# Gate projections behind the scores, norm weight in the K/V weights, query tables that hold q_norm_a, and weights in 16 KB pieces

### What does this kernel compute?

```python
def encoder_layer(h, ...):
    u = rms_norm(h, norm_w) @ w_in
    qa, ka, va, za, qb, kb, vb, zb = jnp.split(u, split_points(), axis=-1)
    qa = apply_axial_rope(rms_norm(qa, q_norm_a), rope_tabs)   # 8 heads
    ka = apply_axial_rope(rms_norm(ka, k_norm_a), rope_tabs)   # 2 heads
    ya = global_gqa(qa, ka, va) * silu(za)                     # all keys
    qb, kb = rms_norm(qb, q_norm_b), rms_norm(kb, k_norm_b)    # 8 heads
    yb = neighbourhood_attention(qb, kb, vb, rpb) * silu(zb)   # 8 x 16 window and the meta tokens, with a bias
    y = jnp.concatenate([ya, yb], axis=-1) @ w_out
    return h + y
```

### What does the change do?

- `battn` pulls the K, V and Q projections of the next pair spread over its 16 score steps (`2 * n + 8` of them) and two pulls after them; the eight gate projections come in a row after the scores. The fourth pair's scores pull nothing, as before, but its score and probability buffers lie elsewhere (`SB3`, `PTB3`), the value tiles of heads A are placed in another order (`vpos`), and the waits of the K/V stage's first 13 tiles, of its input loads' statistics and of its rotary tables point to counts from before the fourth pair.
- The host lays the weights out so that each partition of a `ws` load is one run of 16 KB (before: 16 runs of 1 KB), and `wkv` likewise.
- `wkv` of the prompt is multiplied by `norm_w` once; its K/V tiles are then evicted from the transpose by a plain copy. The sample's K/V stage keeps the product in the eviction.
- The rotary tables of the queries of heads A are loaded at once (`QR`) and multiplied by `q_norm_a`; GpSimd then makes two sine products and the cosine product of each tile straight from `wk`, and VectorE only adds and scales. For the keys the four sine products become two of twice the size.
- The bias table `rpbt` is loaded after the seventh input rows, its maximum is taken after the first pair's projection, and ScalarE and TensorE do not wait for the set-up on VectorE any more.

```diff
+def vpos(seq, c):
+
+    return (c + 51) % 64 if c < seq["nk"] else 64
...
-    def battn(seq, hp, gen):
+    def battn(seq, hp, gen, inside, after):
...
-        for _ in pipe(items, [(0, bs), (0, badd), (0, bexp), (1, bpv), (1, bfin)]):
-            for _ in range(3):
+        done = 0
+        for n, _ in enumerate(pipe(items, [(0, bs), (0, badd), (0, bexp), (1, bpv), (1, bfin)])):
+            want = min(inside, (n + 1) * inside // 16)
+            for _ in range(want - done):
                 next(gen, None)
+            done = want
+        for _ in range(after):
+            next(gen, None)
         free["sc"][hp % 2], free["pv"][hp % 2] = P.get("sc"), P.get("pv")
...
-        P.add("ones_a", {"pv_at": P.get("pv")})
         items = []
         for t in range(nk + 1):
-            it = {"t": t, "np": 128 if t < nk else 16, "what": "qk", "g": 1, "dst": "KAT", "tag": seq["tag"], "rope": (seq["tag"], t)}
-            if t == nk:
+            it = {"t": t, "np": 128 if t < nk else 16, "what": "qk", "g": 1, "dst": "KAT", "tag": seq["tag"], "rope": (seq["tag"], t), "vt": vpos(seq, t)}
+            if t == nk and seq["tag"] == "p":
+                it.update(src=("p", META), slot=10 + t % 2, plain=True)
+            elif t == nk:
                 it["slot"] = META
             elif seq["tag"] == "p":
-                it.update(src=("xall", t), slot=10 + t % 2)
+                it.update(src=("xall", t), slot=10 + t % 2, plain=True)
             elif t < 10:
                 it["slot"] = t
             else:
-                it.update(src=("rest", t - 10), slot=10 + t % 2)
+                it.update(src=("rest", t - 10), slot=8 + t % 2)
             items.append(it)
...
+        P.add("qrope", {"tag": seq["tag"]}, gq=1)
...
-                                  "what": what, "g": 0, "rope": (seq["tag"] + "q", j) if what == "qk" else None})
-        yield from pipe(items, [(4, qtr), (0, rope), (0, pj), (1, ev), (3, qtok), (1, kst), (4, qcp)])
+                                  "what": what, "g": 0, "tag": seq["tag"], "rope": False})
+        yield from pipe(items, [(4, qtr), (0, pj), (1, ev), (3, qtok), (1, kst), (4, qcp)])
...
     for seq in SEQS:
-        if seq["tag"] == "p":
-            gen = bproj(seq, 0)
-            first = norms(seq)
-            for i, _ in enumerate(first):
+        p = seq["tag"] == "p"
+        gen = bproj(seq, 0)
+        if p:
+            for i, _ in enumerate(norms(seq)):
+                if i == 6:
+                    P.add("rpb", {}, dcr=16)
                 if i >= 4:
                     next(gen)
-        else:
-            gen = bproj(seq, 0)
         bias(seq, 0)
         for _ in gen:
             pass
-        if seq["tag"] == "p":
+        if p:
             P.add("wkv", {}, dwk=16)
-        for hp in range(4):
-            gen = iter(())
-            if hp < 3:
-                bias(seq, hp + 1)
-                gen = bproj(seq, hp + 1)
-            battn(seq, hp, gen)
+            P.add("shift", {}, sh=4)
+        n = seq["slots"] + 1
+        for hp in range(3):
+            bias(seq, hp + 1)
+            gen = bproj(seq, hp + 1)
+            battn(seq, hp, gen, 2 * n + 8, 2)
             for _ in gen:
                 pass
-        for _ in kvphase(seq):
+            if p and hp == 1:
+                P.add("wsc", {}, wsc=1)
+        P.add("qrld", {"tag": seq["tag"], "row_free": P.get("proj")}, dqr=16)
+        r_free[0] = dict(P.cnt)
+        gen = kvphase(seq)
+        battn(seq, 3, iter(()), 0, 0)
+        for _ in gen:
             pass
...
+        SB3 = [place(f"SB3_{i}", [128, 768], F32, o_r + 3584 + 3072 * i) for i in range(2)]
+        PTB3 = [place(f"PTB3_{i}", [128, 768], BF16, o_r + 9728 + 1536 * i) for i in range(3)]
...
-            for gi in range(4):
-                SP.dma_start(out=gt[:, gi, :], in_=gains[gi:gi + 1, :].partition_broadcast(128)).then_inc(sem["dc"], 16)
-            SP.dma_start(out=rpbt[:], in_=rpbf[0:1, :].partition_broadcast(128)).then_inc(sem["dc"], 16)
+            SP.dma_start(out=gt[:].rearrange("p g d -> p (g d)"), in_=gains[0:1, :].partition_broadcast(128)).then_inc(sem["dc"], 16)
...
+                elif kind == "rpb":
+                    SP.dma_start(out=rpbt[:], in_=rpbf[0:1, :].partition_broadcast(128)).then_inc(sem["dcr"], 16)
+                elif kind == "qrld":
+                    sp.wait_ge("proj", s["row_free"])
+                    SP.dma_start(out=QR[s["tag"]][:], in_=ropes[s["tag"] + "q"][0:8, :, :, :].rearrange("j p a d -> p j a d")).then_inc(sem["dqr"], 16)
                 elif kind == "rope":
                     r = s["r"]
                     sp.wait_ge("qp", at("qp"))
                     sp.wait_ge("qr", at("qr"))
-                    sp.wait_ge("bex", at("bex"))
+                    sp.wait_ge("bex", s["bex_free"])
...
-                    POOL.dma_start(out=ws[s["slot"]][:], in_=w_src(s["g"])).then_inc(sem[f"dw{s['slot']}"], 16)
+                    POOL.dma_start(out=ws[s["slot"]][:].rearrange("p c n -> p (c n)"), in_=w_grp[s["g"], :, :]).then_inc(sem[f"dw{s['slot']}"], 16)
                 elif kind == "wkv":
                     po.wait_ge("xtr", at("xtr"))
-                    POOL.dma_start(out=wkv[:], in_=w_in[:, C_KV:C_KV + 512].rearrange("(c p) n -> p c n", p=128)).then_inc(sem["dwk"], 16)
+                    po.wait_ge("proj", at("proj"))
+                    POOL.dma_start(out=wkv[:].rearrange("p c n -> p (c n)"), in_=w_kv[:, :]).then_inc(sem["dwk"], 16)
                 elif kind == "bias":
...
-                elif kind == "kst" and s.get("rope"):
+                elif kind == "kst" and s["g"] == 0:
+                    k, b = s["k"] % 3, s["k"] % 2
+                    rq = QR[s["tag"]]
+                    xv = wk[k][:].rearrange("p (h a s d) -> p h a s d", h=2, a=2, s=2)
+                    ov = wt2[b][:].rearrange("p (h a s d) -> p h a s d", h=2, a=2, s=2)
+                    sv = rq[:, s["j"], 1, :].rearrange("p (a s d) -> p a s d", a=2, s=2)
+                    po.wait_ge(*s["ev"])
+                    po.wait_ge("qt", s["k"] - 1)
+                    po.wait_ge("gq", at("gq"))
+                    for h2 in range(2):
+                        POOL.tensor_tensor(out=ov[:, :, :, h2, :], in0=xv[:, :, :, 1 - h2, :],
+                                           in1=sv[:, :, h2, :].unsqueeze(1).broadcast_to([128, 2, 2, 32]), op=ALU.mult)
+                    POOL.tensor_tensor(out=heads(wt1[b][:]), in0=heads(wk[k][:]), in1=rq[:, s["j"], 0, :].unsqueeze(1).broadcast_to([128, 2, 128]),
+                                       op=ALU.mult).then_inc(sem["qp"], 1)
+                elif kind == "kst" and s["g"] == 1:
                     k, b, q0 = s["k"] % 3, s["k"] % 2, at("qp")
                     rt = rope_t[s["r"]]
                     po.wait_ge(*s["ev"])
                     po.wait_ge("qt", s["k"] - 1)
-                    po.wait_ge("bex", at("bex"))
+                    po.wait_ge("bex", s["bex_free"])
                     POOL.tensor_tensor(out=heads(wxg[b][:]), in0=heads(wk[k][:]), in1=gt[:, s["g"], :].unsqueeze(1).broadcast_to([128, 2, 128]),
                                        op=ALU.mult).then_inc(sem["qp"], 1)
                     po.wait_ge("qp", q0 + 1)
                     po.wait_ge(f"drope{s['r']}", s["rope_at"])
-                    xv = wxg[b][:].rearrange("p (a s j) -> p a s j", a=4, s=2)
-                    ov = wt2[b][:].rearrange("p (a s j) -> p a s j", a=4, s=2)
+                    xv = wxg[b][:].rearrange("p (h a s j) -> p h a s j", h=2, a=2, s=2)
+                    ov = wt2[b][:].rearrange("p (h a s j) -> p h a s j", h=2, a=2, s=2)
                     sv = rt[:, 1, :].rearrange("p (a s j) -> p a s j", a=2, s=2)
-                    for hh in range(2):
-                        for h2 in range(2):
-                            ins = POOL.tensor_tensor(out=ov[:, 2 * hh:2 * hh + 2, h2, :], in0=xv[:, 2 * hh:2 * hh + 2, 1 - h2, :],
-                                                     in1=sv[:, :, h2, :], op=ALU.mult)
+                    for h2 in range(2):
+                        ins = POOL.tensor_tensor(out=ov[:, :, :, h2, :], in0=xv[:, :, :, 1 - h2, :],
+                                                 in1=sv[:, :, h2, :].unsqueeze(1).broadcast_to([128, 2, 2, 32]), op=ALU.mult)
                     ins.then_inc(sem["qp"], 1)
-                    if s["g"] == 1:
-                        POOL.tensor_tensor(out=heads(wt1[b][:]), in0=heads(wxg[b][:]), in1=rt[:, 0, :].unsqueeze(1).broadcast_to([128, 2, 128]),
-                                           op=ALU.mult).then_inc(sem["qp"], 1)
-                        po.wait_ge("qp", q0 + 3)
-                        POOL.tensor_tensor(out=wt1[b][:], in0=wt1[b][:], in1=wt2[b][:], op=ALU.add).then_inc(sem["qp"], 1)
+                    POOL.tensor_tensor(out=heads(wt1[b][:]), in0=heads(wxg[b][:]), in1=rt[:, 0, :].unsqueeze(1).broadcast_to([128, 2, 128]),
+                                       op=ALU.mult).then_inc(sem["qp"], 1)
```

(86 more changed lines are left out.)

32 lines of the change are left out of this document (7 added, 25 removed).

### What did one profiled run look like?

The page is one execution under the profiler, slowest core; times in us unless marked ns, Lnnn a source line. Parts: engine busy times, 40 slices in busy tenths (PEclk is TensorE's granted clock), DMA queues, the critical chain, the costliest instruction groups (busy, mean ns, idle before and its releaser), DMA issues.

```text
span 2695.1 us, 59173 instructions; the slowest of 8 cores (2667.6 to 2695.1 us)
## 1 busy us (share of the span) xinstructions
PE 2309.5 (86%) x20948; PEld 1678.6 (62%) x20948; DVE 1113.6 (41%) x2225; ACT 1511.3 (56%) x3271; POOL 549.0 (20%) x973
## 2 busy tenths in 40 slices
PE   3897979589999789999999957799797778799988
PEld 2786867444444576555555535688686645585577
DVE  5643545489998630000000013334454357702222
ACT  3444454477776337999999911124444445339900
POOL 0000000068888740000000000000000038710000
PEclk9998989699999999999999978999898889999999
DMA  8673343166664551000000078865443214560079
GB/s 197 132 109 58 52 62 48 35 226 231 233 234 172 91 83 17 1 1 2 1 2 1 2 150 194 175 105 71 58 56 50 32 52 108 93 81 2 2 155 190
DMA packets 209953, 240.13 MB, mean 89 GB/s; under 512 B 9472, under 2 KB 196608, under 8 KB 196608
## 3 DMA queue, kind: packets, MB, share of 16 engines
q0 software_dynamic: 137520, 83.92, 23.8%
q1 hardware_dynamic: 53712, 135.63, 15.5%
q10 hardware_dynamic: 18432, 16.79, 1.8%
HBM read 303.44 MB, written 16.78 MB: 119 GB/s over the span
## 4 chain that ended last, share of the span: by engine, by line
PE 58%; DMA 13%; DVE 9%; issue 7%; ACT 7%; POOL 5%; DVEq 0%; ACTq 0%; SPq 0%; POOLq 0%
PE psA L822 15%; PE psB L822 14%; PE psB L872 13%; PE psA L859 10%; DMA xf<-xall 3%; DMA ws<-w_out 3%; POOL wt L558 3%; PE psA L798 2%; DVE xb L667 2%; DMA y<-ysb 2%; ACT xb L582 2%; ACT PTB L618 2%; DMA xres<-xloc_p 1%; POOL wxg L549 1%; PE psA L848 1%
## 5 line engine op out<-in xcount | busy, mean ns | idle before, releaser
L626 ACT ACTIVATE PT<-psA,negc 128x1024 bf16<-128x1024 f32 x640 | 649.9, 1186 | 7.5 <-PE psA L859 5.1
L872 PEld LDWEIGHTS psB<-VAE,PT 128*128 128x128 bf16 (+1 forms) x5248 | 316.8, 97 | 274.4 <-issue 251.6
L822 PE MATMUL psB<-ws,xnT 128*128 128x256 bf16 x3584 | 445.7, 279 | 24.8 <-ACT ZGB L612 20.2
L822 PE MATMUL psA<-ws,xnT 128*128 128x256 bf16 x3584 | 446.2, 280 | 20.1 <-ACT ZGB L612 19.7
L872 PE MATMUL psB<-VAE,PT 128*128 128x129 bf16 (+1 forms) x5248 | 407.6, 219 | 19.8 <-DVE OE L766 12.6
L822 PEld LDWEIGHTS psB<-ws,xnT 128*128 128x128 bf16 x3584 | 350.3, 100 | 77.6 <-issue 30.3
L822 PEld LDWEIGHTS psA<-ws,xnT 128*128 128x128 bf16 x3584 | 351.3, 100 | 72.7 <-issue 24.6
L859 PE MATMUL psA<-QTA,KAT 128*128 128x512 bf16 (+1 forms) x1312 | 394.5, 381 | 0.6 <-ACT OGA L612 0.6
L599 ACT ACTIVATE junk<-wk 128x128 bf16<-128x128 f32 x612 | 184.1, 301 | 259.9 <-DVE wk L695 251.9
L766 DVE COPY OE<-psB 128x516 f32<-128x516 f32 x32 | 22.3, 696 | 706.9 <-PE psB L872 706.9
L582 ACT ACTIVATE xb<-xf 128x2048 bf16<-128x2048 f32 x93 | 177.6, 1910 | 212.1 <-PE psA L798 64.8
(11 more groups left out here) (86 smaller groups left out, 2535.4 us busy)
## 6 DMA issues: line engine op xcount, KB each, us to landing
xf<-xall SPq DMA_DIRECT2D x64, 1024.0 KB, 5.6
ws<-w_in POOLq DMA_DIRECT2D x48, 1024.0 KB, 9.7
ws<-w_out POOLq DMA_DIRECT2D x16, 1024.0 KB, 15.4
y<-ysb ACTq DMA_DIRECT2D x128, 128.0 KB, 5.9
xf<-xloc_p SPq DMA_DIRECT2D x13, 1024.0 KB, 5.1
xf<-xloc_s SPq DMA_DIRECT2D x10, 1024.0 KB, 10.5
rope<-rope_p SPq DMA_DIRECT2D x65, 128.0 KB, 5.5
xres<-xloc_p SPq DMA_DIRECT2D x64, 128.0 KB, 7.0
```

Source lines behind the costliest of these rows:

```text
L626: ACTE.activation(out=PT[p][:].rearrange("p (a n) -> p a n", a=2), in_=psA[:, 2 * pr:2 * pr + 2, :], func=ACT.Exp, bias=negc[:, 0:1]).then ...
L822: ins = PE.matmul(proj_bank(pu)[:, 0:n], lhsT=lhs, rhs=w[:, c, :], start=(c == 0), stop=(c == 15))
L872: ins = PE.matmul(pso(j), lhsT=pt[:m, i * 512 + j * 128:i * 512 + (j + 1) * 128], rhs=VAE[:m, c, g, 0:129], start=(s["u"] == 0 and i == 0 ...
```

### How fast was the old version?

| what | before |
|---|---|
| time, median of 3 runs (lowest to highest) | 2691.0 us (2688.8 to 2703.7) |
| the profiled execution's own time | 2696.2 us |
| its span, slowest core (all cores) | 2695.1 us (2667.6 to 2695.1) |
| TensorE matmul busy | 2309.5 us, 86% |
| ScalarE busy | 1511.3 us, 56% |
| VectorE busy | 1113.6 us, 41% |
| GpSimd busy | 549.0 us, 20% |
| granted TensorE clock, slowest core | 0.951 |
| `ws` loads from `w_in`, 48 of 1 MB as landed, issue to landing | 9.7 us median |
| `ws` loads from `w_out`, 16 of 1 MB as landed, issue to landing | 15.4 us median |
| ScalarE table loads (25 before Silu, 26 before others) | 51 of 1.28 us |

### What was expected?

TensorE, busy 86% of the span, was taken to set the pace, with 386 us of gaps to win. Terms 30 + 28 + 20 + 15 + 9 = 102 us off 2691 gave 2589, stated as 2588 us, range 2545 to 2640.

### What happened to the run time?

New time over old: 0.9455, so faster.

| | before | after |
|---|---|---|
| median of 4 runs each (lowest to highest) | 2695.3 us (2688.8 to 2703.7) | 2549.3 us (2545.2 to 2551.7) |
| the profiled execution's own time, and its span | 2696.2 us, 2695.1 us | 2549.3 us, 2548.2 us |
| granted TensorE clock, slowest core | 0.951 | 0.965 |

The ratio is 0.9455, with a 95% interval of 0.9423 to 0.9488: 146 us, or 5.5%, faster.

A forecast was written before the change was run, and what follows sets the result against it.

The forecast's parts named there:

- The first step: Whole kernel: TensorE, busy 86% of the span, sets the pace, so only its 386 us of gaps can be won.
- the place of the gate projections: Score steps: gates in a row need two table changes a pair; 30 of 40 us of TensorE's eviction waits won.
- Query projections: Queries, both sequences: gain product, half the sine instructions and table loads leave GpSimd's chain; 28 of 51 us won.
- Weights in long pieces: Output weights, K/V weights and residual loads: 16 KB pieces instead of 1 KB shorten the waits, 20 us.
- The forecast's way to a slower kernel: Weight loads: weights arrive later than TensorE wants; 2 us at each of 64 loads gives 2717 us; slower, chance 0.03.
- K/V projection: K/V stage: VectorE's cheaper eviction and earlier first loads reach only the 10% TensorE is not busy; 15 of about 350 us.
- Start: Kernel start: VectorE, held until 19.2 us by the bias table's load, begins earlier; input loads bind next; 9 us.

### Why the prediction came out inside its range, with terms that did not

The forecast was 2588 us with a range of 2545 to 2640 us; the measured time is 2549.3 us, 4 us above the lower end of the range: 146 us less than before, where 102 us were forecast. The direction and the place of the largest gain were right. Of the five terms, one was far too small and two had no net gain behind them. The first step, that the change can only win what lies in TensorE's gaps, left something out: 31 us of the 147 us of span came from the matmuls' own time, which fell from 2309.5 to 2278.3 us, as they ran at a higher granted clock (0.951 before, 0.965 after).

**The main cause is the place of the gate projections.** This term was sized at 30 us and brought about 95 to 106 us. With only the order of the projections changed in the old kernel, it took 2600.4 and 2620.8 us, and the two stages of heads B took 94.6 us less; with the gates put back between the scores in the new kernel, it took 2650.1 and 2681.8 us, and these stages 105.9 us more. The forecast counted two table changes a pair for the new order, and that is what the kernel does (21 loads are left of 51). But it took TensorE's 39.9 us of waits for gate evictions as the whole price. The runs showed three things beside it. First, the table reloads also held back the Exps, for which TensorE waited 52.8 us before and 27.5 us after. Second, matmuls after such a gap ran slower: in one pair the granted clock was 0.93 before and 1.00 after, and over both stages of heads B the matmuls were busy 30.7 us less (793.4 to 762.7 us), beside 72.2 us less of gaps. Third, the order helps by itself: with the gates inside but evicted by Exp, so that no table changed, heads B were still 38 us longer than in the changed kernel. The two projections that are pulled ahead of each pair's transposes are 12.6 us of this; what makes the remaining 25 us was not found, only that 14 us of them are slower matmuls.

The run with the gates inside that differed only in the function of their eviction (2586.7 to 2592.6 us) puts 68.1 us on the 46 table loads that it took away, 1.48 us each; the change took away 30, about 44 us by the same price, an estimate. By the Trainium skill ("ScalarE: Activation LUTs", What ACT_TABLE_LOAD costs), a load takes about 1283 ns, and a switch of tables about 2.66 us with a drain. The trace agrees with the first figure, 1.28 us for each of the 51 loads. It does not show the second, and the measurement decides here: the load at 237.65 us began 0.01 us after the end of the Exp ahead of it, and a load taken away saved 1.48 us.

**Query projections: 28 us forecast, 39 us measured** (18.8 us in the prompt's stretch, 19.8 us in the sample's). The mechanism was right: GpSimd's chain of products and table loads was the limit. The forecast allowed too much for what would stay: TensorE was busy 40.9 of 55 us before and 49.7 of 55.4 us after. With the old products put back alone (a gain product and four sine products a tile on GpSimd, the cosine product on VectorE) the kernel took 2568.2 to 2578.4 us, and 10.7 us of the sample's gain and 8.8 us of the prompt's were lost; the rest fits the tables that are no longer loaded tile by tile (GpSimd waited 9.2 us for them in the sample's 32 tiles), which the forecast named but did not price apart. The changed kernel needs 78.1 us for the sample's 32 tiles, 2.4 us a tile, and GpSimd then waits for VectorE: 11.1 of 55.4 us.

**Weights in long pieces: 20 us forecast, nothing measured in the sum.** This step failed. With 1 KB pieces put back alone the kernel took 2549.2 us, against 2549.3. The wait of 28.0 us for the first output weights did go, but the prompt's output projection became only 10.5 us shorter, of which 4.8 us go with the pieces; heads B gained 7.3 us by them. And the sample's output projection, of which the forecast said nothing, grew from 124.5 to 148.0 us, 17.0 us of it by the pieces: at six weight loads the store of the result issued behind the load landed only with it, after 10.1 to 11.9 us (median of all stores 4.1 us), all four store buffers were held, and TensorE stopped for 2.8 to 4.5 us. After five of these six stops it went on at half its speed (3.57 us for 16 matmuls instead of 1.76). The forecast's way to a slower kernel had the right kind, long pieces that disturb other work, but saw it in the weights' own arrival; these came on time (no wait over 2.7 us). The queue of the weight loads moved the same 83.92 MB in far fewer packets, 10800 after the change against 137520 before.

While such a load was under way, 92 packets of stores passed in 5 us beside 99 packets of weights, and the weights' took 81.5% of the DMA engines' time, the stores' 6.3%. The Trainium skill ("DMA: Bandwidth & Descriptors", Queues, rings and completion order) says that an engine takes turns between its queues packet by packet and drains a whole packet before it switches. The rows agree with taking turns: about one for one, with packets in the weights' queue 13 times as large as before. What the profile counts as a packet need not be what the page calls one, so the size of a turn is not shown by them. No run changed the queues or the buffers of the stores; that the turns are the whole cause is argued from these rows.

**K/V projection: 15 us forecast, 8.9 us measured.** VectorE's eviction from the transpose fell from 2281 to 1217 ns as meant. The first two lines are from 140 us of this stage, before and after; the third is such a stretch after (us; busy us and instructions of PE, PEld, DVE, ACT, POOL; granted clock, DMA share, GB/s):

```profile
L679 DVE TENSOR_TENSOR xnT<-psA,normw 128x2048 bf16<-128x2048 bf16 x25 | 57.0, 2281 | 1.6 <-PE psA L798 1.6
```

```profile
L736 DVE COPY xnT<-psA 128x2048 bf16<-128x2048 bf16 x26 | 31.6, 1217 | 1.5 <-PE psA L853 1.2
```

```profile
680.00:820.00 140.00, 128.22 (x917) 69.45 (x915) 104.67 (x170) 105.34 (x300) 106.64 (x146) 1.00 0.62 209
```

TensorE was already busy 126.3 us of such a stretch and was busy 128.2 us after. The room was named rightly, 13.7 us in 140; most of it stayed. What the cheaper eviction and the earlier first loads brought of the 8.9 us was not measured apart.

**Start: 9 us forecast, nothing measured.** VectorE started 11.5 us earlier, but ScalarE then waited longer for the input rows, whose loads the forecast had named as the next limit (21.8 us in the first 160 us before, 33.2 us after):

```profile
ACT xb L582 <- DMA xf<-xloc_p: 21.8, 8, 8.6
```

```profile
ACT xb L619 <- DMA xf<-xloc_p: 33.2, 12, 7.9
```

The first pair's scores ended at 238.9 us, 2.9 us earlier than in the kernel with the order of the projections alone (241.8 us). With 1 KB pieces put back they ended at 244.0 us, so the 2.9 us belong to the pieces, and no gain of the earlier start is left.

The sum came as near as it did partly by luck. The gates' term was 65 to 76 us too small and the queries' 11 us; against them stood 35 us of the weights', the K/V and the start's terms that did not come. The weights' term came to nothing because of the 17.0 us in the sample's output projection, which no term held; the other 6.5 us by which that stage grew are not explained.

### What carries over to other kernels?

Price a table change on ScalarE by what it holds up, not by the wait rows of one tile: count the Exps that come late with it, and read the granted clock of the stretch, since the matmuls after gaps of 3 to 4.5 us took up to twice as long. Group functions of one table, and put the group where another engine's chain has an end to be filled. When loads are made of longer pieces, look at every small transfer with few buffers that shares the DMA engines with them: here the stores lost what the loads had won (17.0 us in one stage, against about 12 us in the others).

### What did the runs show of the hardware?

After a gap of 3.25 us, 16 matmuls of 256 columns took 3.46 us, and after one of 4.5 us 3.57 us; without a gap they took 1.76 us from start to start. After gaps of 0.43, 0.55 and 2.76 us they kept their speed. These are the two levels of TensorE's clock, 1.2 and 2.4 GHz.

On GpSimd, two products of 128x128 in place of four of 128x64 took 481 ns each instead of 441, so the number of instructions counted for more than their elements. The product of 128x256 took 841 ns from the table in `QR` and 726 ns from the gains. The same product from the gains took 1390 ns in the K/V projection of the changed kernel, a difference that no run explains.

While a weight load in pieces of 16 KB was under way, a 128 KB store issued 0.2 us behind it landed only with it, after 10.1 to 11.9 us at six places; the median store took 4.1 us.

A VectorE copy of 128x2048 bf16 from PSUM took 1217 ns, where the product with a broadcast operand took 2281 ns.
